# Half of the lead tiles' four-tap convolutions on TensorE, carries on GpSimd, and the samples' tile second

**Profile.** The page is one execution under the profiler, slowest core; times in us unless marked ns, Lnnn a source line. Parts: engine busy times, 40 slices in busy tenths (PEclk is TensorE's granted clock), DMA queues, the critical chain, the costliest instruction groups (busy, mean ns, idle before and its releaser), DMA issues.

```text
span 965.1 us, 14140 instructions; the slowest of 8 cores (953.5 to 965.1 us)
## 1 busy us (share of the span) xinstructions
PE 838.6 (87%) x4104; PEld 393.3 (41%) x4104; DVE 489.7 (51%) x785; ACT 415.1 (43%) x668; POOL 256.2 (27%) x411
## 2 busy tenths in 40 slices
PE   3634767678988999999979999999999999999997
PEld 1212433434444444444424444444444444444443
DVE  5888886897878732311041545671451755131013
ACT  2689765656836652300033536521534641143111
POOL 7422221465321443211112232200333310033100
PEclk9858788999999999999989899999999999999999
DMA  9997300789924767687969766834865742475442
GB/s 229 228 188 198 109 1 3 144 165 193 188 68 65 160 141 149 150 158 140 207 168 308 237 155 126 151 75 132 278 147 143 152 86 67 133 261 153 142 143 88
DMA packets 71210, 145.52 MB, mean 151 GB/s; under 512 B 8288, under 2 KB 8416, under 8 KB 70368
## 3 DMA queue, kind: packets, MB, share of 16 engines
q0 software_dynamic: 23472, 47.46, 31.6%
q1 hardware_dynamic: 43056, 78.20, 25.8%
q10 hardware_dynamic: 4608, 18.96, 6.0%
HBM read 158.42 MB, written 26.28 MB: 191 GB/s over the span
## 4 chain that ended last, share of the span: by engine, by line
PE 67%; DMA 10%; DVE 8%; issue 7%; ACT 6%; POOL 1%; ACTq 1%; DVEq 0%; POOLq 0%; SPq 0%
PE ps L464 21%; PE ps L487 15%; PE ps L388 14%; PE ps L452 7%; PE ps L501 6%; DMA sb_ring<-wall 4%; DMA sb_xsl<-xp 2%; PE ps L371 2%; DMA wscr<-sb_ring 2%; DVE sb_t_i L1744 2%; DVE sb_t_xc L1600 1%; PE ps L420 1%; PE ps L426 1%; ACT L985 1%; POOL sb_xsl L2560 1%
## 5 line engine op out<-in xcount | busy, mean ns | idle before, releaser
L464 PE MATMUL ps<-sb_hT,sb_ring 128*128 128x512 bf16 (+1 forms) x896 | 182.2, 357 | 10.0 <-DMA sb_ring<-wscr 4.2
L1072 ACT ACTIVATE sb_rl<-ps 128x512 bf16<-128x512 f32 (+1 forms) x160 | 88.2, 552 | 165.3 <-PE ps L464 160.9
L1592 DVE TENSOR_TENSOR sb_xsl<-ps,sb_xsl 128x512 f32<-128x512 f32 (+1 forms) x48 | 41.6, 868 | 183.2 <-PE ps L501 151.8
L988 ACT ACTIVATE sb_junk<-sb_xsl 128x1024 bf16<-128x1024 f32 x46 | 48.4, 1053 | 184.0 <-DVE sb_xsl L1592 176.1
L464 PEld LDWEIGHTS ps<-sb_hT,sb_ring 128*128 128x128 bf16 x896 | 88.0, 100 | 97.2 <-issue 21.4
L388 PE MATMUL ps<-sb_hT,sb_ring 128*128 128x512 bf16 (+1 forms) x512 | 121.3, 386 | 5.5 <-ACT sb_t_xb L1020 2.0
L487 PE MATMUL ps<-sb_ring,sb_uT 128*128 128x512 bf16 x464 | 111.5, 381 | 6.6 <-ACT sb_rl L1072 4.5
L2641 POOL TENSOR_TENSOR sb_uT<-sb_rl 128x512 bf16<-128x512 bf16 x64 | 71.4, 1116 | 136.9 <-ACT sb_rl L1072 136.8
L1592 DVE TENSOR_TENSOR sb_uT<-sb_rl 128x512 bf16<-128x512 bf16 x64 | 28.5, 445 | 128.7 <-ACT sb_rl L1072 128.6
L1600 DVE SCALAR_TENSOR_TENSOR sb_t_xc<-sb_t_xb,sb_par,sb_t_xc 128x512 f32<-128x512 f32 (+1 forms) x108 | 86.2, 829 | 8.5 <-ACT sb_t_xc L1010 5.9
L464 PE MATMUL ps<-sb_hT,sb_uS 128*128 128x512 bf16 x384 | 85.3, 379 | 0.0
(11 more groups left out here) (117 smaller groups left out, 1032.8 us busy)
## 6 DMA issues: line engine op xcount, KB each, us to landing
sb_ring<-wscr SPq DMA_DIRECT2D x128, 256.0 KB, 3.3
sb_ring<-wall POOLq DMA_DIRECT2D x108, 256.0 KB, 5.5
sb_uS<-wscr SPq DMA_DIRECT2D x96, 256.0 KB, 2.7
wscr<-sb_ring SPq DMA_DIRECT2D x64, 256.0 KB, 4.9
sb_xsl<-xp ACTq DMA_DIRECT2D x16, 512.0 KB, 8.7
sb_xsl<-xl ACTq DMA_DIRECT2D x6, 1024.0 KB, 11.1
yp<-sb_xsl POOLq DMA_DIRECT2D x10, 512.0 KB, 7.6
sb_uS<-wall POOLq DMA_DIRECT2D x20, 256.0 KB, 4.8
```

The source lines that it names most:

```text
L464: ins = mm(out=bank_ap(b, t.N), lhsT=w[:, kc * 128:(kc + 1) * 128], rhs=h_ap(t, True, kc, 0, t.N), start=(kc == 0), stop=(kc == 7))
L988: eng.activation(out=junk[:], in_=x, func=AF.Square, accum_out=ss_).then_inc(done, 1)
L1072: eng.activation(out=rl[:, (k % 3) * 512:(k % 3) * 512 + t.N], in_=bank_ap(state["bank"]["up", t, fc], t.N), func=AF.Relu).then_inc(a_relu, 1)
L1592: return eng.tensor_tensor(out=out, in0=in0, in1=in1, op=op)
```

**Starting point.**

- median of 3 executions: 966.19 us (963.78 to 969.62)
- profiled execution, its own time: 966.69 us
- its span (slowest core): 965.1 us; cores 953.5 to 965.1
- PE busy: 838.6 us, 87%
- DVE busy: 489.7 us, 51%
- ACT busy: 415.1 us, 43%
- GpSimd (POOL) busy: 256.2 us, 27%
- chain that ended last: PE 67%, DMA 10%, DVE 8%, issue 7%, ACT 6%

**Reference program.**

```python
def hybrid_layer(x, conv_a_buf, lru_buf, h0, ...):
    hn = rms_norm(x, norm1_g)
    g_b, g_c, x_a, x_l, g_l = split(hn @ w_in)             # 5 x 512 channels
    c_a, new_conv_a = causal_depthwise_conv(g_c * x_a, conv_a_buf, conv_a_w)   # 3 taps
    out_a = g_b * c_a
    c_l, new_lru_buf = causal_depthwise_conv(x_l, lru_buf, lru_conv_w)         # 4 taps
    h_seq, h_last = rg_lru(c_l + lru_conv_b, h0, ...)      # h_t = a_t * h_(t-1) + b_t
    out_b = h_seq * gelu(g_l)
    x = x + concat([out_a, out_b]) @ w_out
    hm = rms_norm(x, norm2_g)
    return x + square(relu(hm @ w_up)) @ w_down
```

**Change tried.**

- The order of the tiles in the x_l branch becomes L0, S, L1, L2, L3, M0 (it was L0, L1, S, L2, L3, M0). The samples' rows are loaded right behind those of L0. The places of rows in the row buffer change to suit, and all engines' orders in this stage are rewritten.
- For blocks 0 and 1 of L0 to L3 (8 of the 16 convolutions of these tiles) PE does all four taps: four float32 matmuls against 128x128 diagonal matrices, which DVE makes once (eight of them), into a PSUM bank; ACT evicts it and adds the bias. The three `tap` instructions on DVE fall away there.
- The copy of the scan's last column (`h0`) moves from DVE to GpSimd, for all tiles.
- The halo of mixer A: the matmuls of all four blocks go to one bank for each of gc and xa, and DVE's 16 small instructions become 4 wider ones.

```diff
 L0, L1, L2, L3 = LS = [Tile("L%d" % i, "L", i, 512, 1) for i in range(4)]
 M0, M1, M2, M3 = MS = [Tile("M%d" % i, "M", i, 512, 1) for i in range(4)]
 S = Tile("S", "S", 0, 256, 4)
-MIX = [L0, L1, S, L2, L3, M0, M1, M2, M3]
+MIX = [L0, S, L1, L2, L3, M0, M1, M2, M3]
 GATED = [S] + MS
 CHAIN = LS + MS
 
-X_SLOT = {S: (0, 1), M0: (4, 5, 6, 7), M1: (2, 3, 8, 9), M2: (0, 1, 4, 5), M3: (6, 7, 2, 3)}
-L_SLOT = {L0: (0, 2), L1: (4, 6), L2: (2, 4), L3: (6, 2)}
+X_SLOT = {S: (0, 1), M0: (6, 7, 4, 5), M1: (2, 3, 8, 9), M2: (0, 1, 6, 7), M3: (4, 5, 2, 3)}
+L_SLOT = {L0: (2, 4), L1: (6, 2), L2: (4, 6), L3: (2, 4)}
 H1 = {L0: 0, L1: 1, S: 2, L2: 0, L3: 1, M0: 0, M1: 2, M2: 2, M3: 2}
 H2 = {S: 2, M0: 1, M1: 0, M2: 0, M3: 0}
 N1 = [(S, 0), (S, 1)] + [(M0, j) for j in range(4)] + [(M1, j) for j in (0, 2, 3, 1)] + [(t, j) for t in (M2, M3) for j in range(4)]
...
+CONV_PE = [(t, c) for t in LS for c in range(2)]
+TAPS = [(t, c) for t in MIX for c in range(4) if (t, c) not in CONV_PE]
+
+
 def ring_slot(n):
...
     _seen[_k] = _seen.get(_k, 0) + 1
     RING_USE.append(_seen[_k])
 PROJ_USE, PROJ_PREV = uses(proj_slot, len(PSTREAM))
-X_LOADS = [(t, u) for t in (L0, L1) for u in range(2)] + [(S, 0), (S, 1), (L2, 0), (L2, 1), (L3, 0), (L3, 1)] + \
+X_LOADS = [(L0, 0), (L0, 1), (S, 0), (S, 1)] + [(t, u) for t in (L1, L2, L3) for u in range(2)] + \
     [(M0, j) for j in range(4)] + [(M1, j) for j in (0, 2, 3, 1)] + [(t, j) for t in (M2, M3) for j in range(4)]
...
         ba_, bx_, apar = par[:, 48:52], par[:, 52:56], par[:, 56:60]
         stT3 = par[:, 60:156].rearrange("p (c r) -> p c r", r=24)
         der = sb("der", [128, 32])
+
+        diag = {(c, k): mix[:, (4 * c + k) * 512 + 256:(4 * c + k + 1) * 512].bitcast(F32) for c in range(2) for k in range(4)}
...
-            def halo(k, c, b):
-                n = 2 * c + (k == "xa")
-                state["bank"]["hal", k, c] = take(b, v_hal, 4 + 4 * c + (1 if k == "gc" else 3))
-                project(k, L3, c, b, 2, 510).then_inc(m_hal, 1)
+            def halo(k, b):
+
+                state["bank"]["hal", k] = take(b, v_hal, 5 if k == "gc" else 7)
+                for c in range(4):
+                    oc = OC[k] + c
+                    pe.wait_ge(l_in[oc], 16)
+                    pe.wait_ge(v_hL, 8 * LS.index(L3) + 8)
+                    w = w_in(oc)
+                    for kc in range(8):
+                        ins = mm(out=bank_ap(b)[:, 2 * c:2 * c + 2], lhsT=w[:, kc * 128:(kc + 1) * 128], rhs=h_ap(L3, False, kc, 510, 2),
+                                 start=(kc == 0), stop=(kc == 7))
+                ins.then_inc(m_hal, 1)
+
+            def conv(t, c, b):
+
+                state["bank"]["conv", t, c] = take(b, a_xc0, U(t, c) + 1)
+                pe.wait_ge(v_dg, 8)
+                pe.wait_ge(p_head, U(t, c) + 1)
+                pe.wait_ge(v_xb, U(t, c) + 1)
+                xb = TS_[U(t, c) % NT]["xb"]
+                for k in range(4):
+                    ins = mm(out=bank_ap(b), lhsT=diag[c, k], rhs=xb[:, k:k + 512], start=(k == 0), stop=(k == 3))
+                ins.then_inc(m_conv, 1)
...
             xl(L0, 1, 5)
             ss(L0, 1, 3)
             xl(L0, 2, 6)
-            xl(L0, 3, 7)
+            tp1(S, 0, 7)
+            xl(L0, 3, 2)
+            tp1(S, 1, 7)
+            conv(L0, 0, 4)
+            conv(L0, 1, 5)
+            gate(L0, 0, 0, 4)
+            gate(L0, 0, 1, 6)
             ss(L1, 0, 3)
+            xl(S, 0, 5)
+            gate(L0, 1, 0, 7)
+            gate(L0, 1, 1, 2)
+            gate(L0, 2, 0, 4)
+            ss(L1, 1, 3)
+            gate(L0, 2, 1, 6)
+            xl(S, 1, 7)
+            gate(L0, 3, 0, 4)
+            gate(L0, 3, 1, 6)
+            xa(S, 0, 2)
+            gc(S, 0, 4)
+            gl(S, 0, 6)
+            gate(S, 0, 0, 5)
+            gate(S, 0, 1, 7)
+            gate(S, 1, 0, 5)
+            gate(S, 1, 1, 7)
+            xl(S, 2, 2)
+            gb(S, 0, 4)
+            xa(S, 1, 5)
+            gc(S, 1, 7)
+            for n in range(0, 2):
+                ss(L2, n, 3)
+            gl(S, 1, 2)
+            xl(S, 3, 4)
+            gb(S, 1, 5)
             xl(L1, 0, 4)
-            xl(L1, 1, 5)
-            ss(L1, 1, 3)
-            tp1(S, 0, 6)
-            tp1(S, 1, 7)
-            for n in range(0, 2):
-                gate(L0, 0, n, 2)
...
                     k = L_SLOT[t][j]
-                    if n >= 4:
+                    if n >= 3:
...
             def xc0(t, c):
+
                 T, u = TS_[U(t, c) % NT], U(t, c)
                 act.wait_ge(l_par, 16)
-                act.wait_ge(v_xb, u + 1)
+                if (t, c) in CONV_PE:
+                    act.wait_ge(m_conv, CONV_PE.index((t, c)) + 1)
+                    eng.activation(out=T["xc"][:], in_=bank_ap(state["bank"]["conv", t, c]), func=AF.Identity, bias=lcb[:, c:c + 1]).then_inc(a_xc0, 1)
+                    return
+                act.wait_ge(v_xb, U(t, c) + 1)
                 act.wait_ge(p_head, u + 1)
                 xb3 = v3(T["xb"][:, 0:t.Sq * (t.L + 3)], t.Sq)
...
             load_par()
             for n in range(0, 2):
                 x_load(L0, n)
             for n in range(0, 2):
-                x_load(L1, n)
+                x_load(S, n)
+            x_load(L1, 0)
...
+            def diagonals(c):
+
+                dve.wait_ge(p_set, 1)
+                dve.wait_ge(l_par, 16)
+                for k in range(4):
+                    ts(diag[c, k], identb[:], lcw[:, 4 * k + c:4 * k + c + 1], ALU.mult).then_inc(v_dg, 1)
...
             def xcb(t, c):
                 T, u = TS_[U(t, c) % NT], U(t, c)
-                dve.wait_ge(v_c3, u + 1)
+                if (t, c) in CONV_PE:
+                    dve.wait_ge(a_xc0, u + 1)
+                else:
+                    dve.wait_ge(v_c3, TAPS.index((t, c)) + 1)
...
-                dve.wait_ge(v_h0, H(t, c) - 3)
+                dve.wait_ge(p_h0, H(t, c) - 3)
                 eng.tensor_tensor_scan(out=T["i"][:], data0=r_ap(t, c), data1=T["xc"][:], initial=h0_p[:, c:c + 1], op0=ALU.mult,
                                        op1=ALU.add).then_inc(v_scan, 1)
-
-            def h0(t, c):
-                T, u = TS_[U(t, c) % NT], U(t, c)
-                dve.wait_ge(v_scan, u + 1)
-                if t is L3:
-                    ts(h0_p[:, c:c + 1], T["i"][:, 511:512], flag[:, 0:1], ALU.mult).then_inc(v_h0, 1)
-                else:
-                    eng.tensor_copy(out=h0_p[:, c:c + 1], in_=T["i"][:, 511:512]).then_inc(v_h0, 1)
 
             def mixb(t, c):
...
-            def halo(c, step):
-
-                r2 = rstd[:, 512 + 510:512 + 512]
-                tmp = htmp[:, 2 * c:2 * c + 2]
-                hp = halp[:, 2 * c:2 * c + 2]
-                n = 4 + 4 * c + step
+            def halo(step):
+
+                r2 = rstd[:, 512 + 510:512 + 512][:, None, :].to_broadcast([128, 4, 2])
+                tmp = htmp.rearrange("p (c k) -> p c k", c=4)
                 if step == 0:
-                    dve.wait_ge(m_hal, 2 * c + 1)
+                    dve.wait_ge(m_hal, 1)
                     dve.wait_ge(a_re, 4)
-                    tt(tmp, bank_ap(state["bank"]["hal", "gc", c], 2), r2, ALU.mult).then_inc(v_hal, 1)
+                    tt(tmp, bank_ap(state["bank"]["hal", "gc"], 8).rearrange("p (c k) -> p c k", c=4), r2, ALU.mult).then_inc(v_hal, 1)
                     return
-                dve.wait_ge(v_hal, n)
+                dve.wait_ge(v_hal, 4 + step)
                 if step == 1:
                     tt(tmp, tmp, r2, ALU.mult).then_inc(v_hal, 1)
                 elif step == 2:
-                    dve.wait_ge(m_hal, 2 * c + 2)
+                    dve.wait_ge(m_hal, 2)
                     dve.wait_ge(p_set, 1)
-                    tt(hp, bank_ap(state["bank"]["hal", "xa", c], 2), tmp, ALU.mult).then_inc(v_hal, 1)
+                    tt(halp, bank_ap(state["bank"]["hal", "xa"], 8), htmp, ALU.mult).then_inc(v_hal, 1)
                 else:
-                    ts(hp, hp, flag[:, 0:1], ALU.mult).then_inc(v_hal, 1)
...
             derive_a()
+            for n in range(0, 2):
+                diagonals(n)
             derive_b()
+            for n in range(0, 2):
+                hL(L0, 0, n)
             derive_c()
             for n in range(0, 2):
-                hL(L0, 0, n)
-            for n in range(0, 2):
                 hL(L0, 1, n)
             for n in range(0, 2):
-                hL(L1, 0, n)
+                scale1(S, n)
+            hT1(S, 0)
             for n in range(0, 3):
                 xb(L0, n)
-            tap(L0, 0, 1)
+            for n in range(0, 2):
+                hL(L1, 0, n)
             xb(L0, 3)
-            for n in range(1, 3):
-                tap(L0, n, 1)
-            hL(L1, 1, 0)
-            tap(L0, 3, 1)
-            hL(L1, 1, 1)
+            hT1(S, 1)
+            xcb(L0, 0)
+            for n in range(0, 2):
+                hL(L1, 1, n)
+            xcb(L0, 1)
+            for n in range(1, 4):
```

(340 more changed lines are left out.)

1804 lines of the change are left out of this document (757 added, 1047 removed).

**Outcome.** Run time went down by 1.4%.

The kernel after took 951.69 us (median; 951.09 to 954.5), the kernel before 965.3 us in the same comparison: a ratio of 0.9858, 95% interval 0.982 to 0.9896, 13.6 us. The forecast was 949 us, between 932 and 965. Medians are taken over all executions; the ratios leave out those in which one die of the chip ran at a lower clock and longer.

What follows compares the result with a forecast made beforehand. The prediction took DVE as fullest in the first 300 us, with time won only if PE reaches its nearly full steady part earlier. Of 26 us relief it counted 17: 966 - 17 = 949 us, between 932 and 965 8 times in 10.

Steps and rivals of the forecast that it cites:

- DVE is relieved by about 26 us: First 300 us, DVE: taps 21.2 us, column copies 2.5, carries and halo about 3 off; diagonals add 1 to 2.
- PE's added matmuls take 27.5 us at the full clock, 60 us at the low one, and the first fits into PE's idle time: PE, 30 to 300 us: 32 float32 matmuls add 27.5 to 60 us; PE idles 78 us, so the best case fits.
- One convolution on PE takes 3.4 us where three taps took 2.65, so only the queue gets shorter: First 300 us: 3.4 us on PE against 2.65 us of taps; a chain alone gets no shorter, DVE's queue does.
- Two thirds of the relief are won, 17 us: First 300 us: 17 of 26 us become time; ACT's load and waits between engines take the rest.
- The samples' tile second brings gated work and up chunks into 90 to 150 us: Samples' gated work and up chunks reach PE sooner, in 90 to 150 us, where PE is busy 38 of 60 us.
- The way to the other side, added matmuls in front of other work, 974 us: Low-clock matmuls take 60 us, about 25 before gates and projections in PE's order, against 17 back: 974 us; slower: 0.10.

**Why the prediction was right, and where it was not.**

The main cause of the gain is the three taps of eight blocks taken off DVE, in an order of all engines that was written for it; neither of the two wins by itself. With these taps alone put back, and the rest of the change kept, the kernel took 967.4 us, as much as the kernel before (ratio 0.999, 0.9969 to 1.0011), against 0.9858 for the whole change. With the taps put back and PE's added matmuls still made, their result unused, it took 963.6 us (0.9954): at the same work and about the same clock of PE, DVE's queue is worth about 9 us. The samples' first up matmul starts at 168.1 and 169.3 us in these two runs, at 168.7 in the kernel before and at 159.2 in the kernel after. And with the same eight convolutions moved to PE in the old order, the kernel took 989.3 us, 22 us more than before.

- **DVE is relieved by about 26 us: right.** It is busy 461.6 us, was 489.7: 28.1 us less. By the busy time of the groups, the work that moved accounts for 27.0: taps 21.2, column copies 5.2 (all 32, where the prediction's sum had 16 and the four carries of L3), halo 2.3, less 1.7 for the diagonals. The rest is the net of instructions that took longer or shorter than before.
- **PE's added matmuls take 27.5 us at the full clock, 60 us at the low one, and the first fits into PE's idle time: right.** They take 28.4 us, and no record of them ran at half speed. With taps and matmuls both left out the kernel took 951.9 us, the same as the kernel after (951.7). So they cost nothing net: they take time in which PE would wait, and raise its clock.
- **One convolution on PE takes 3.4 us where three taps took 2.65, so only the queue gets shorter: right.** Two in a row take 7.09 us in the kernel after. The run without any taps shows that this latency did not hold up the end either.
- **Two thirds of the relief are won, 17 us: too much.** 13.6 of 28.1 us were won, just under half. The term was only argued from ACT's load and the waits between engines, and it was the one that was mis-sized. That the total came within 3 us is in part luck: the share was not worked out from rows, and the sum has no term for the orders of the other engines, which decide between a gain of 1.4% and a loss of 2.3%. After the change PE still stands still for 69.5 of the first 300 us: its longest single wait (15.8 us, before the first sum of squares) is for loads and squares that the change does not touch.
- **The samples' tile second brings gated work and up chunks into 90 to 150 us: this step failed.** The samples' projections do come sooner, but at 40.8 us (were 79.7), ahead of that stretch. The first up chunk runs at 159.2 us (was 168.7), behind it, and the DMA share there went from 0.17 to 0.20 only. It is not the tile's place that brings the up chunks forward: with the new order and the taps on DVE the first one runs at 168.1 us, with the copies on DVE too at 171.0 us. The new order with taps and carries back on DVE took 969.6 us (ratio 1.0032, 1.0008 to 1.0055). By itself it wins nothing, though it shortens PE's wait for the next tile's squares (39.2 us before, 15.1 with the taps back on DVE) and has 7 table loads of ACT fewer in the first 300 us (20 instead of 27, 9 us). In place of the first wait stands one of the gate matmuls for DVE's cast (11.3 us before, 40.5 with the taps back on DVE, 8.4 in the kernel after). It is an order for the kernel with the convolutions on PE, and the taps that were put back stand three in a row ahead of the cast, so these runs do not show what another order could do for taps on DVE.
- **The way to the other side, added matmuls in front of other work, 974 us: it did not happen in this kernel, and it is real.** The same eight convolutions put on PE in the old order took 989.3 us (ratio 1.023). The mechanism was another one than predicted in one half. ACT must take the convolution's result, stood 31.8 us at it, and had the squares for the next tile's mean behind it in its own order. With these squares moved ahead the time fell to 978.3 us. That half is shown. The other 10 us are read from the trace of that run and not tried apart: they look like the way that was predicted, but at the full clock. Convolutions of 14.4 us stand in PE's order in front of the samples' work, whose output projection begins 8 us later than in the kernel before and whose first up matmul 12 us later.
- **Not foreseen: the clock.** PE's added work raised the granted clock of the slowest core from 0.947 to 0.962, and PE's other matmuls took 14.8 us less than before (28.4 us added, busy time only up 13.6). With the taps on DVE, matmuls whose result nobody used raised the clock to 0.960 to 0.965 and the kernel became about 3.6 us faster. So a part of that size of the 13.6 us may be the clock, and about 9 us are the queue. The clock is no gain beside the matmuls that bring it: without taps and matmuls, at 0.948 to 0.955, the time was the same. The Trainium skill ("TensorE: Matmul & The Clock Gate", Part 1) says that a gate sets the array's clock by how busy PE has been; by that rule the runs agree: more PE work and a higher clock, 0.86 to 0.91 in the first 300 us.
- The copy of the scan's last column is worth 2 to 4 us on GpSimd (969.6 us with taps and copies on DVE, 967.4 with the taps alone; the intervals of the two ratios just meet). The new places of rows and the orders behind 300 us were not tried apart; PE's idle time behind 300 us changed by 2.4 us only.

**What to carry to other kernels.**

Look at what the waiting engine waits for, and then at what stands ahead of that instruction in its engine's order. Work moved off a full queue can pay even if the other engine needs longer for it (3.5 us against 2.65 here), if the orders of all engines are written for the move. A sum of waits does not price a queue: the gate matmuls waited 28.1 us in the run without taps and matmuls and 8.4 us in the kernel after, and both took 952 us. The start of the next stage tells more: the first up matmul came 9.5 us earlier in the kernel after, and 21.6 us later in the kernel that lost 22 us.

A move to another engine makes a new wait for the engine that takes the result; ahead of that wait in its order must come what feeds the next tile. And the moved work must not stand in front of other work of its new engine. Otherwise the move costs more than it wins: +2.3% here for the move that is behind the gain of 1.4%, and still +1.0% with the first point mended (that the second point is the rest is read from the trace, not tried). Of 28.1 us of relief 13.6 became time in this case; a larger share needs a trace which shows that nothing else ends the waits.

**What the runs showed of the hardware.**

**DVE's short instructions can be stretched while GpSimd adds.** Two `hL` instructions of DVE, whose median is 0.48 us, took 3.63 us together in the kernel before, while one add of GpSimd ran. Timelines of DVE and of GpSimd, before (start, duration):

```profile
31.81 3.63 DVE L1596 TENSOR_SCALAR sb_hT<-sb_xsl,sb_par 128x512 bf16<-128x512 f32 x2
36.02 0.87 DVE L1596 TENSOR_SCALAR sb_hT<-sb_xsl,sb_par 128x512 bf16<-128x512 f32 x2
```

```profile
31.80 2.94 POOL L2560 TENSOR_TENSOR sb_xsl<-sb_xsl 128x1024 f32<-128x1024 f32 x1
```

The first pair ends 0.70 us after the add does. Over the 32 such instructions the mean fell from 784 ns to 556 ns in the kernel after, 7.3 us of DVE's busy time that no move explains. The medians are alike (482 and 480 ns): the difference lies in a few long ones. In the kernel before three took over 0.65 us (3.02, 4.08 and 3.23), in the kernel after one (2.56), and an add of 2.4 to 2.9 us ran during each of the four. Not every meeting stretches: two others in the kernel after overlapped an add and took 0.49 and 0.48 us. Part of the stretching has only moved: the mean of the 32 casts of full width rose from 448 to 556 ns, 3.5 us in total. Here is one in the kernel after, 1.22 us where the median is 0.43, with the add beside it:

```profile
36.24 1.22 DVE L1714 CAST sb_t_i<-sb_t_xc 128x512 bf16<-128x512 f32 x1 [1.13 <-ACT sb_t_xc L1026]
34.84 2.34 POOL L2482 TENSOR_TENSOR sb_xsl<-sb_xsl 128x1024 f32<-128x1024 f32 x1 [0.48 <-ACT sb_xsl L983]
```

The Trainium skill ("SBUF — State Buffer", "SBUF: two separate sides") says that DVE and GpSimd share a pair of ports as an exclusive lock, held for a whole instruction, where the DVE instruction is in a two-port mode or has two inputs in SBUF. The long ones agree with it, with 3.63 us for two instructions of 0.48 us; in which mode they ran no run shows.

**Work of no use can pay.** Eight unused convolutions on PE raised the granted clock of the first 300 us from 0.86 to 0.91 and the kernel took about 3.6 us less (ratios 0.9954 and 0.999, whose intervals overlap by 0.0005).
